# RWKV chunk inverse on 32x32 blocks, and all sixteen gate projections inside the cache loop

### What is the reference?

```python
def rwkv7_branch(...):                  # r, k, v, decay, a from the projected columns
    def step(S, inp):
        r_t, w_t, k_t, v_t, a_t, b_t = inp
        sa = jnp.einsum('bhij,bhj->bhi', S, a_t)
        S = S * w_t[:, :, None, :] + sa[..., None] * b_t[:, :, None, :] + v_t[..., None] * k_t[:, :, None, :]
        return S, jnp.einsum('bhij,bhj->bhi', S, r_t)
    s_fin, y = lax.scan(step, s0, (r, decay, k, v, -kk, kk * a))
    ...                                  # group norm, bonus, gate

def trunk_layer(x, attend, ...):
    qa, ka, va, pb, gates = jnp.split(rmsnorm(x, ln1_g) @ w_in, SPLIT_IN, axis=-1)
    y_a = attend(qa, ka, va) @ w_br_a
    y_b = rwkv7_branch(pb, ...) @ w_br_b
    g_a, g_b = jnp.split(jax.nn.sigmoid(gates), 2, axis=-1)
    h = x + (g_a * y_a + g_b * y_b) @ w_o
    u = rmsnorm(h, ln2_g) @ w_up
    out = h + (jax.nn.silu(gt) * val) @ w_down      # after a causal convolution of width 3
```

### Which lines change?

The chunk's inverse is built on 32x32 diagonal blocks (four levels, 16 small products where there were 8 of 64x64), and a last pair of products (`across_x`, `across_d`) joins the two blocks. The grams use two 128-column products in place of four 64-column ones, keys and values are stacked so that a product over 128 rows does what two over 64 did, and chunk output and state are no longer accumulated in PSUM over several groups. Chunks are packed to step 39, attention units twice as early, and the sixteen gate projections go into the two free places of each step from four steps behind the last chunk. Their outputs stay in SBUF; behind the loop all b branches are projected first, then all a branches. x is loaded once more. The diff, cut to its core (TensorE's side, the loads, the schedule):

```diff
-SAMPLE_POS = 7
-CHUNK_STAGES = 17
-SAMPLE_STAGES = 21
+SAMPLE_POS = 8
+CHUNK_STAGES = 14
+SAMPLE_STAGES = 19
...
-                if part % 2 and a < 3 * UNITS and (i, part) not in unit_at and unit_free <= now + 5 and 48 * a <= 3 * UNITS * (i + 1):
+                if part % 2 and a < 3 * UNITS and (i, part) not in unit_at and unit_free <= now + 5 and 24 * a <= 3 * UNITS * (i + 1):
...
-                elif n < STAGES and (i, part) not in chunk_at and chunk_free <= now + (5 if last_unit is None else 8) and now + weight_of(n)[0] / 2 <= 40 + 16.5 * (4 * i + part + 1):
+                elif n < STAGES and (i, part) not in chunk_at and chunk_free <= now + (5 if last_unit is None else 8) and now + weight_of(n)[0] / 2 <= 40 + 20 * (4 * i + part + 1):
...
+GATES = 2 * NG
+GATE_FROM = LAST_CHUNK + 4
+GATE_SLOTS = 2 * (STEPS - GATE_FROM)
+GATE_KS = [range(KT * GATES * j // GATE_SLOTS, KT * GATES * (j + 1) // GATE_SLOTS) for j in range(GATE_SLOTS)]
+OTHERS = NG
+W_TILES = GATES + OTHERS + KT
...
+BR_PAIR = (0, 1, 3, 0, 1, 3, 2, 3, 0, 1, 2, 3, 0, 1, 2, 3)
...
+        side = (slice(0, C), slice(C, P))
         def heads():
             for hp in range(HP):
-                for half in range(2):
-                    yield hp, slice(64 * half, 64 * half + 64)
+                for h in range(2):
+                    yield hp, h, side[h], side[1 - h]
+        def block_heads():
+            for hp in range(HP):
+                for h in range(2):
+                    for b in range(2):
+                        at_ = C * (1 - h) + B * b
+                        yield hp, h, b, slice(at_, at_ + B)
...
+            def block_grams(n):
                 c = chunk_of(n)
-                sR, sK, sV, sA, sB = (a[:, :, cols_of(c)] for a in (R, K, V, AL, BE))
-                if k == 0 and n == 0:
-                    e.wait_ge(pr_done, 1)
-                if k == 0 and n:
-                    e.wait_ge(ch_ye, n - (n > SAMPLE_POS))
-                if k == 2:
-                    e.wait_ge(st_ready, n + 1 - (n > SAMPLE_POS))
-                if k == 0 and n == SAMPLE_POS + 1:
-                    e.wait_ge(ss_st, HP)
-                if k == 3:
-                    e.wait_ge(ch_ev, n * 5 + 1)
-                ops = (((sA, sB), (sB, sA)), ((sK, sA), (sB, sR)), ((sK, sR), (sV, None)), ((sB, None), (sK, None)))[k]
-                for j, (lhs, rhs) in enumerate(ops):
-                    for hp, r in heads():
-                        right = rhs[r, hp, :] if rhs is not None else ident[r, r]
-                        i = e.matmul(ps[r, k % 3, j * 256 + hp * C:j * 256 + (hp + 1) * C], lhs[r, hp, :], right,
+                sA, sB = AL[:, :, cols_of(c)], BE[:, :, cols_of(c)]
+                e.wait_ge(st_ready, n + 1 - (n > SAMPLE_POS))
+                for kind, (lhs, rhs) in enumerate(((sA, sB), (sB, sA))):
+                    for hp, h, b, q in block_heads():
+                        at_ = 8 * B + kind * HP * B + hp * B
+                        i = e.matmul(ps[q, 2, at_:at_ + B], lhs[side[h], hp, b * B:(b + 1) * B], rhs[side[h], hp, b * B:(b + 1) * B],
                                      start=True, stop=True)
                 i.then_inc(ch_g, 1)
+            def grams(n):
+                c = chunk_of(n)
+                sK, sB = K[:, :, cols_of(c)], BE[:, :, cols_of(c)]
+                if n == 0:
+                    e.wait_ge(pr_done, 1)
+                elif n == SAMPLE_POS + 1:
+                    e.wait_ge(ss_st, HP)
+                else:
+                    e.wait_ge(ch_ye, n - (n > SAMPLE_POS))
+                for hp in range(HP):
+                    for h in range(2):
+                        r = side[h]
+                        for lhs, q in ((sK, side[h]), (sB, side[1 - h])):
+                            i = e.matmul(ps[q, h, 2 * C * hp:2 * C * (hp + 1)], lhs[r, hp, :], rw[r, hp:hp + 13:12, cols_of(c)],
+                                         start=True, stop=True)
+                i.then_inc(ch_g, 1)
+            def turned(n):
+                c = chunk_of(n)
+                sK, sV, sB = (a[:, :, cols_of(c)] for a in (K, V, BE))
+                e.wait_ge(ch_ev, n + 1)
+                for hp in range(HP):
+                    for lhs, at_, other in ((sK, 0, 0), (sB, 0, 1), (sV, HP * C, 0)):
+                        for h in range(2):
+                            r, q = side[h], side[h ^ other]
+                            i = e.matmul(ps[q, h, at_ + hp * C:at_ + (hp + 1) * C], lhs[r, hp, :], ident[r, r], start=True, stop=True)
+                i.then_inc(ch_g, 1)
             def level_x(c, l):
-                if l == 0:
-                    e.wait_ge(ch_amt, number(c) + 1)
-                    e.wait_ge(ch_ev, number(c) * 5 + 5)
                 e.wait_ge(ch_te, versions(c) + (l + 1))
-                for hp, r in heads():
-                    i = e.matmul(ps[r, 0, hp * C:(hp + 1) * C], amt[r, l, hp, :], tt[r, 0, hp, :], start=True, stop=True)
+                for hp, h, b, q in block_heads():
+                    i = e.matmul(ps[q, 2, (8 + hp) * B:(9 + hp) * B], amt[q, l, hp, :], tt[q, 0, hp, :], start=True, stop=True)
                 i.then_inc(ch_x, 1)
             def level_d(c, l):
                 e.wait_ge(ch_xe, products(c) + (l + 1))
-                for hp, r in heads():
-                    e.matmul(ps[r, 2, hp * C:(hp + 1) * C], tt[r, 1, hp, :], xx[r, hp, :], start=True, stop=True)
-                for hp, r in heads():
-                    i = e.matmul(ps[r, 2, 256 + hp * C:256 + (hp + 1) * C], xx[r, hp, :], tt[r, 1, hp, :],
-                                 start=True, stop=True)
+                for hp, h, b, q in block_heads():
+                    e.matmul(ps[q, 2, hp * B:(hp + 1) * B], tt[q, 1, hp, :], xx[q, hp, :], start=True, stop=True)
+                for hp, h, b, q in block_heads():
+                    i = e.matmul(ps[q, 2, (HP + hp) * B:(HP + hp + 1) * B], xx[q, hp, :], tt[q, 1, hp, :], start=True, stop=True)
+                i.then_inc(ch_d, 1)
+            def across_x(c):
+                e.wait_ge(ch_te, versions(c) + LEVELS - 1)
+                for hp, h, b, q in block_heads():
+                    if b == 0:
+                        below = slice(q.start + B, q.stop + B)
+                        i = e.matmul(ps[below, 2, (8 + hp) * B:(9 + hp) * B], gm[q, h, hp, C + B:2 * C], tt[q, 0, hp, :], start=True, stop=True)
+                i.then_inc(ch_x, 1)
+            def across_d(c):
+                e.wait_ge(ch_xe, products(c) + LEVELS - 1)
+                for hp, h, b, q in block_heads():
+                    low_ = slice(q.start + B * (1 - b), q.stop + B * (1 - b))
+                    lhs = ident[low_, low_] if b else xx[low_, hp, :]
+                    i = e.matmul(ps[q, 2, hp * B:(hp + 1) * B], lhs, tt[low_, 1, hp, :], start=True, stop=True)
                 i.then_inc(ch_d, 1)
             def chunk_w(c):
                 e.wait_ge(st_ready, c + 1)
+                e.wait_ge(ch_kv, number(c) + 1)
                 sA = AL[:, :, cols_of(c)]
                 for a in range(2):
                     cols = slice(a * C, (a + 1) * C)
                     for b in range(2):
-                        for r in halves:
-                            e.matmul(ps[r, b, cols], sA[r, 2 * a + b, :], st[r, 2 * a + b, :], start=True, stop=False)
+                        for h in range(2):
+                            e.matmul(ps[side[1 - h], b, cols], sA[side[h], 2 * a + b, :], st[side[h], 2 * a + b, :], start=True, stop=False)
                     for b in range(2):
-                        for r in halves:
-                            i = e.matmul(ps[r, b, cols], mm1[r, 0, 2 * a + b, :], mkv[r, 1, 2 * a + b, :], start=False, stop=True)
+                        for h in range(2):
+                            i = e.matmul(ps[side[1 - h], b, cols], gm[side[h], h, 2 * a + b, C:2 * C], kv[side[h], h, HP + 2 * a + b, :],
+                                         start=False, stop=True)
                 i.then_inc(ch_w, 1)
             def chunk_u(c):
                 e.wait_ge(ch_we, c + 1)
                 e.wait_ge(ch_te, versions(c) + LEVELS)
-                for hp, r in heads():
-                    i = e.matmul(ps[r, 2, hp * C:(hp + 1) * C], tt[r, 1, hp, :], ww[r, hp, :], start=True, stop=True)
+                for hp, h, r, q in heads():
+                    i = e.matmul(ps[q, 2, hp * C:(hp + 1) * C], tu[q, hp, :], ww[q, hp, :], start=True, stop=True)
                 i.then_inc(ch_u, 1)
             def chunk_y(c):
+                sR = R[:, :, cols_of(c)]
+                for hp, h, r, q in heads():
+                    e.matmul(ps[r, 0, hp * C:(hp + 1) * C], st[r, hp, :], sR[r, hp, :], start=True, stop=True)
                 e.wait_ge(ch_ue, c + 1)
-                sR = R[:, :, cols_of(c)]
-                def state(hp):
-                    for r in halves:
-                        e.matmul(ps[r, 2, hp * C:(hp + 1) * C], bk[r, 0, hp, :], uu[r, hp, :], start=True, stop=False)
```

(150 more changed lines are left out.)

446 lines of the change are left out of this document (211 added, 235 removed).

### What did one profiled run look like?

The page is one execution under the profiler, slowest core; times in us unless marked ns, Lnnn a source line. Parts: engine busy times, 40 slices in busy tenths (PEclk is TensorE's granted clock), DMA queues, the critical chain, the costliest instruction groups (busy, mean ns, idle before and its releaser), DMA issues. The chain is left out here.

```text
span 1279.8 us, 33392 instructions
## 1 busy us (share of the span) xinstructions
PE 1202.4 (94%) x14384; PEld 1096.9 (86%) x14384; DVE 700.8 (55%) x1089; ACT 412.7 (32%) x776; POOL 423.7 (33%) x300
## 2 busy tenths in 40 slices
PE   6999998998988888988889999999999999999997
PEld 6998997776766666756779999999999999999997
DVE  6467896454555554575583224248777877740003
ACT  5142331433333333222551221334343433341210
POOL 3343354011101110100162423635555555564440
PEclk9999998999999999999999999999999999999999
DMA  5222134999797788789822212312222222222222
GB/s 215 100 101 68 67 134 181 407 348 351 281 383 280 279 331 333 281 290 388 331 67 67 83 50 83 132 45 83 83 83 83 83 83 83 95 91 87 72 82 75
DMA packets 58853, 216.30 MB, mean 169 GB/s; under 512 B 6673, under 2 KB 9106, under 8 KB 57938
## 3 DMA queue, kind: packets, MB, share of 16 engines
q1 hardware_dynamic: 58706, 214.17, 45.8%
HBM read 207.78 MB, written 6.37 MB: 167 GB/s over the span
## 5 line engine op out<-in xcount | busy, mean ns | idle before, releaser
L698 PE MATMUL ps<-buffer_at 128*128 128x288 f32 (+2 forms) x5760 | 777.0, 297 | 6.3 <-DVE buffer_at L2290 5.3
L698 PEld LDWEIGHTS ps<-buffer_at 128*128 128x128 f32 x5760 | 770.1, 190 | 13.2 <-POOL buffer_at L1634 6.9
L1634 POOL TENSOR_TENSOR buffer_at<-buffer_at 128x1024 fp32r<-128x1024 f32 (+1 forms) x118 | 314.6, 2670 | 401.3 <-ACT buffer_at L1326 400.7
L1326 ACT ACTIVATE buffer_at<-buffer_at 128x1024 fp32r<-128x1024 f32 (+1 forms) x118 | 129.1, 1099 | 360.2 <-PE ps L698 266.5
L1686 POOL TENSOR_TENSOR buffer_at<-buffer_at 128x256 f32<-128x256 f32 x45 | 40.3, 925 | 325.6 <-DVE buffer_at L1943 325.6
L2043 DVE TENSOR_REDUCE buffer_at<-ps 128x1 f32<-128x256 f32 (+1 forms) x68 | 28.0, 412 | 105.9 <-PE ps L1067 105.8
L1100 PE MATMUL ps<-buffer_at 128*32 128x128 f32 x2048 | 71.9, 278 | 8.1 <-issue 5.8
L2347 DVE SCALAR_TENSOR_TENSOR buffer_at<-buffer_at 128x592 f32<-128x592 f32 x44 | 70.9, 1611 | 15.3 <-ACT buffer_at L1604 15.3
L1067 PE MATMUL ps<-buffer_at 128*32 128x256 f32 x1024 | 70.5, 388 | 2.5 <-issue 2.5
L1100 PEld LDWEIGHTS ps<-buffer_at 128*32 128x32 f32 x2048 | 53.1, 111 | 17.4 <-issue 11.2
L1420 ACT ACTIVATE buffer_at<-ps,buffer_at 128x256 f32<-128x256 f32 (+1 forms) x68 | 31.6, 465 | 84.7 <-DVE buffer_at L2043 84.5
(11 more groups left out here) (259 smaller groups left out, 1325.3 us busy)
## 6 DMA issues: line engine op xcount, KB each, us to landing
buffer_at<-in_kvcache SPq DMA_DIRECT2D x256, 512.0 KB, 6.1
buffer_at<-in_w_up SPq DMA_DIRECT2D x44, 512.0 KB, 3.4
buffer_at<-in_w_in SPq DMA_DIRECT2D x42, 512.0 KB, 3.5
buffer_at<-in_w_down SPq DMA_DIRECT2D x16, 704.0 KB, 4.0
buffer_at<-in_w_br SPq DMA_DIRECT2D x8, 512.0 KB, 3.5
buffer_at<-in_w_o SPq DMA_DIRECT2D x8, 512.0 KB, 4.0
buffer_at<-in_xin SPq DMA_DIRECT2D x4, 576.0 KB, 7.1
buffer_at<-in_xin SPq DMA_DIRECT2D x1, 2304.0 KB, 10.4
```

Source lines behind the costliest of these rows:

```text
L698: ins = e.matmul(out, lhs, rhs[:, cols], start=(start and i == 0), stop=(stop and i == 2))
L1326: e.activation(hi[:, :, :], raw, ACT.Copy).then_inc(w_hi, 1)
L1634: e.tensor_tensor(lo[:, :, :], raw, hi[:, :, :], ALU.subtract).then_inc(w_lo, 1)
```

### What were the times without the change?

| | us |
|---|---|
| median of three runs | 1277.19 (1276.58 to 1277.67) |
| profiled execution, its own time | 1281.58 |
| span of the profiled execution | 1279.8 |
| TensorE (PE) busy | 1202.4 (94% of the span) |
| VectorE (DVE) busy | 700.8 (55%) |
| ScalarE (ACT) busy | 412.7 (32%) |
| GpSimd (POOL) busy | 423.7 (33%) |
| input read from HBM | 207.78 MB |

### What did the forecast say?

TensorE was taken to bound the kernel where the change acts. 1277 less 9 (work), 15 (loop idling) and 4 (branch wait), plus 2 (VectorE near TensorE's pace in the branches), gave 1251; predicted 1252 us, range 1230 to 1274.

### Did it help?

The edit cost 4.0% of the run time.

| | before | after |
|---|---|---|
| median, us | 1277.43 (1276.58 to 1280.72) | 1330.89 (1322.20 to 1332.68) |
| ratio | | 1.040, 95% interval 1.0366 to 1.0435 |
| span of the profiled execution | 1279.8 | 1328.0 |
| TensorE busy | 1202.4 (94%) | 1198.4 (90%) |
| mean granted clock of TensorE | 0.989 | 0.942 |

What follows compares the result with a forecast made beforehand.

Steps and rivals of the forecast that it cites:

- TensorE bounds the loop, and moved gate products cost there what they save behind it: In the loop, TensorE is busy 33.0 of 40 us; moving 13.5 gate projections in costs what it saves behind.
- A record on the small tiles costs 28 ns, like the narrowest row; the levels then cost 16 us more, the chunks in all 9 less: Inverse levels: 2.7 us each at 28 ns a record, 16 us more over eight chunks; net work 9 us less.
- The other term: Interleaved output and state group in the chunks: 18 us instead of 41, 23 less, without accumulation and with 48 records for 80.
- The denser packing fills idle time, 15 us less: In the loop, denser packing and gate pieces in late steps' free places remove some 15 of 45 us idle.
- All b branches first save 4 of 5.4 us: Around 665 us, VectorE gets 25 us of products to finish the a side in, saving 4 of TensorE's 5.4 us wait.
- The way to the other side: Small records cost 42 ns, levels and joining pair take 65 us more, no idling gained: about 1313 us; slower 0.14.

### Why was the prediction wrong?

The prediction was 1252 us, range 1230 to 1274, faster with a chance of 0.82. Measured were 1330.89 us for 1277.43. The main cause: TensorE used its instructions up faster than they came. The inverse's products on 32x32 tiles take 12.5 ns a record; in the crowded steps of the cache loop blocks of 256 instructions were used up in 2.7 to 5.0 us, and the next block was not there. TensorE stands still for 57 us in the loop without any engine to wait for (21 before), 47 of them in 18 stops of 1.5 us or more. Its clock is at half (1.2 for 2.4 GHz) for 102 us of work (9 before); 67 of these lie in 13 falls that begin within 2 us of the end of such a stop. With a quarter of the records over the same columns (the chunks' arithmetic changed) the stops were 18 us, the half-clock work 25, and the kernel took 1253.4 us, 1.8% less than before the change.

In terms of the measured spans: the chunks' work fell by 56 us, against 50 more of idling, 41 of half clock and 13 by which the moved projections cost more in the loop than went behind it, 48 in all.

- *TensorE bounds the loop, and moved gate products cost there what they save behind it.* Right in the first part. In the second it was 13 us out: the moved products added 92.5 us in the loop and the rest shrank by 79.3. Behind the loop TensorE's work fell by 82 us only, some 4 of half clock counted against it (an estimate), and its waits rose by 2.5. For the other 6 us no run shows a cause.
- *A record on the small tiles costs 28 ns, like the narrowest row; the levels then cost 16 us more, the chunks in all 9 less.* Wrong in size, by a factor of two: 12.5 ns at full clock, levels 53.4 us for 84.6, and the chunks' work 56 us less. The nearest row had 128 rows of weights and 64 columns; four small tiles side by side are faster. The other term, the output and state products at 18 us for 41, was right: 17.2. The Trainium skill, in "TensorE: Matmul & The Clock Gate", section "Back-to-back issue gap", gives a floor of about 25 ns for products of 1 to 64 columns; the trace doesn't agree for these, at 12.5 ns.
- *The denser packing fills idle time, 15 us less.* This is the step that failed. Idling went from 45 to 95 us. Of the 45 us of before, 21 had "issue" as their releaser (no engine waited for), and the prediction took them as filler room like the rest. Most of it was a want of instructions already then: 18 of the 21 stops of over 0.4 us, 16 us, at the same place of a block of 256; after the change 28 of 29, 55 us. Products of the same schedule with a quarter of the instructions brought the 57 us down to 18, so it is the many short instructions that made them longer. The waits for other engines did not shrink either, but grew from 23 to 38 us. In the softmax chain the transposes waited less for ScalarE's exponentials (11.1, then 5.7 us), and the values products more for its copies (2.2, then 9.4).
- *The clock.* It was no term of the sum, as it stood at 1.00 in nearly all of the loop. It cost some 41 us more than before (an estimate: at half clock a record takes 1.8 times as long). The same attention lines, 3072 records, took 161.4 us for 142.4.
- *All b branches first save 4 of 5.4 us.* Not so. The waits behind the loop were 5.3 and 1.0 us and are now 4.5 and 3.6, and the clock falls at both (waits of TensorE, then windows):

```profile
PE ps L1174 <- DVE buffer_at L2172: 4.5, 1, 4.5
PE ps L737 <- DVE buffer_at L2317: 3.6, 1, 3.6
```

```profile
775.00:785.00 10.00, 6.39 (x29) 6.41 (x29) 8.33 (x15) 3.79 (x6) 0.40 (x1) 0.66 0.15 52
785.00:795.00 10.00, 6.04 (x46) 5.79 (x44) 9.11 (x23) 2.97 (x6) 4.87 (x4) 0.98 0.16 52
795.00:805.00 10.00, 9.50 (x52) 9.51 (x53) 3.05 (x11) 2.31 (x4) 2.04 (x2) 0.67 0.17 54
```

  The one of 3.6 us comes first, at 775 us: it is the split of the b side's input on VectorE, which stands behind the last gate's readout. The one of 4.5 us, at 791 us, is the transposition of the samples' attention, put after three b products, for which VectorE's 15 combining operations (6.1 us) are not yet done. Placing it later among the eight b products was not tried.
- *The way to the other side* was put at 1313 us, by records at 42 ns and no gain from idling. The time came out beyond it, in the main by a mechanism that it doesn't have: the records were cheap, and the cheapness starved the engine. When each of these records was given four times the columns, 62 us more of work in their lines, the kernel took 1322.9 us, no more than without them. What it had right is that the crowded steps wait for their chains: of the 50 us more of idling, 15 are waits for other engines, among them the levels' for VectorE (2.6, then 8.7 us) and the prompt's attention for ScalarE (0.8, then 5.5).

The sum of the spans: 0.5 us ahead of the loop, 127.0 in it, -79.3 behind it, 48.2 in all.

The Trainium skill, in "Runtime: NRT & Kernel Launch", section "Instruction fetch mechanics", says that instructions come in blocks of 16 KiB, 256 of them, through a DMA queue of the sequencer's own, the next page during the current one, and that crossing a boundary is mostly hidden. The blocks are as the trace has them. Most crossings are hidden in both kernels, but not all: of 65 in the loop of the kernel before, 18 show a stop of over 0.4 us, 16 us in all; of 82 in the kernel after 28 do, and they cost 55 us. The Trainium skill, in "TensorE: Matmul & The Clock Gate", Part 1, has it that activity is what releases the throttle and that there are two levels; the falls near the long stops agree.

What the experiments did not settle is what decides the clock. With the 64x64 products of the kernel before cut into twice as many records of half the columns, it was at half for 60 us of work without a long stop for instructions, and a wide filler product a step gave back only 14 of 102 us of half-clock work. Of the 20 falls in the loop of the kernel after, 13 begin within 2 us of the end of a long stop for instructions and 3 of another long wait; at 4 there is neither. Whether a fetch is slowed by the cache stream on the same DMA engines was not tried either. Behind the loop, with less traffic but also with longer blocks, the packet of the next block had landed 0.8 us before the current one was begun (median), and in the loop 3.2 us after it.

### What carries over to other kernels?

Before cutting products into smaller ones on TensorE, take the engine's idle time with no releaser and see whether it falls at every 256th instruction, the semaphore instructions counted in. If it does, the instruction supply is a limit already, and fewer, longer records can be worth more than less arithmetic. A kernel that is 90% busy on TensorE isn't safe from half clock: compare a line that the change did not touch, and if it got dearer, look at the clock. Work that is cheap by its rows may be dear by what it does to the engine's supply, so a sum of rows should have the rate of instructions beside it.

### What did the runs show of the hardware?

- A float32 record on 32x32 tiles, four side by side, costs 12.5 ns from start to start with 32 columns and about 30 with 128; one on 64x64 tiles 32 to 40 ns with 64 columns and 34 with 32.
- In the kernel after, all 18 stops for instructions of 1.5 us or more (up to 5.2) came behind blocks of 256 TensorE instructions that were used up in 2.7 to 5.0 us; in the kernel before the two that reached 1.5 us (1.6 and 1.9) came behind blocks of 6.1 and 5.4. Of the 148 stops of over 0.4 us with no releaser in the loops of the seven traces, 135 came at instruction 193 or 194 of 256, semaphore instructions counted in, and ended 1.2 to 1.7 us after a 16,384-byte packet had landed.
- In the loops of all seven traces no two such packets started less than 3.2 us apart, and one took 0.9 to 1.8 us.
- At half clock the records of 128 and 256 columns cost 1.8 times as much, those of 32 columns on small tiles 1.4 to 1.8 times.
